# A fused decoder layer on eight cores: earlier tile loads, reciprocal roots ahead of the pool sums, the first decay moved into the second pass, gate products on VectorE and the squared decay on ScalarE

### Which function is being tuned?

```python
def rg_lru(x, h0, wa, ba, wx, bx, lam):
    bsz, s, _ = x.shape
    xh = x.reshape(bsz, s, N_LRU_HEADS, LRU_HEAD_DIM)
    r = jax.nn.sigmoid(jnp.einsum('bshi,hij->bshj', xh, wa).reshape(bsz, s, D_LRU) + ba)
    i = jax.nn.sigmoid(jnp.einsum('bshi,hij->bshj', xh, wx).reshape(bsz, s, D_LRU) + bx)
    log_a = -LRU_C * r.astype(jnp.float32) * jax.nn.softplus(-lam.astype(jnp.float32))
    a = jnp.exp(log_a)
    mult = jnp.sqrt(-jnp.expm1(2.0 * log_a))
    bterm = mult * (i * x).astype(jnp.float32)
    bterm = bterm.at[:, 0].add(a[:, 0] * h0.astype(jnp.float32))

    def combine(left, right):
        al, bl = left
        ar, br = right
        return al * ar, ar * bl + br

    _, h = lax.associative_scan(combine, (a, bterm), axis=1)
    return h.astype(x.dtype), h[:, -1].astype(h0.dtype)

...
def layer(x, lru_buf, h0, pool_buf, ffn_buf, start, ...):
    h = rmsnorm(x, norm1_g)
    z = jnp.einsum('bsd,de->bse', h, w_in)
    zx = z[..., :D_LRU]
    zg = z[..., D_LRU:2 * D_LRU]
    zp = z[..., 2 * D_LRU:]
    xc, new_lru_buf = causal_dwconv(zx, lru_buf, lru_conv_w, lru_conv_b)
    hl, h_last = rg_lru(xc, h0, lru_wa, lru_ba, lru_wx, lru_bx, lru_lambda)
    lru_out = hl * jax.nn.gelu(zg)
    pool_out, new_pool_buf = pool_mixer(zp, pool_buf, pool_w, pool_scale, start)
    mixed = jnp.concatenate([lru_out, pool_out], axis=-1)
    x = x + jnp.einsum('bse,ed->bsd', mixed, w_out)
    h2 = rmsnorm(x, norm2_g)
    ...
```

### What was edited?

- The loads of tiles 4 to 7 are issued once the second part of the input weights (the pool's) has landed, and no longer behind the third; the pool state is loaded behind them.
- In the first pass GpSimd computes all four reciprocal roots before the tree sums, and TensorE takes the transposes and the gates ahead of the gate projections. Tiles 6 and 7 use the buffers of the second norm.
- The decay of the first pass moves to ScalarE's list of the second pass, behind its convolution copies and ahead of its pool copies, with the root behind it.
- a^2 is a second exponential on ScalarE, with twice the scale and bias, instead of a product on GpSimd; the root stands right behind the decay and ahead of the first square of the second norm.
- The product with the gelu gate moves from GpSimd to VectorE, behind each pair of scans. The four operations on the feed-forward state move from GpSimd to VectorE, into the last pass, and their input is loaded one pass earlier.

```diff
--- before.py
+++ after.py
...
@@ -470,10 +474,10 @@
                 e.dma_start(out=stlc.rearrange("p a b c -> p (a b c)"), in_=stlc_d[:, :]).then_inc(s["in_stlc"], 16)
 
                 q.wait_ge(s["in_win1"], 16)
+                for j in N1_OF[1]:
+                    load_xa(j)
                 e.dma_start(out=stpool.rearrange("p a b c -> p (a b c)"), in_=stpool_d[:, :]).then_inc(s["in_stpool"], 16)
                 q.wait_ge(s["in_win2"], 16)
-                for j in N1_OF[1]:
-                    load_xa(j)
                 e.dma_start(out=sth.rearrange("p a b -> p (a b)"), in_=sth_d[:, :]).then_inc(s["in_sth"], 16)
                 e.dma_start(out=g2r, in_=g2r_d[:, :]).then_inc(s["in_g2"], 16)
                 for j in range(3):
...
@@ -494,7 +498,7 @@
                         turn_n1(j)
                     for j in ahead[2:]:
                         load_xa(j)
-                    if k == NSEG - 1:
+                    if k == NSEG - 2:
 
                         q.wait_ge(s["v_n1xn"], NTILES)
                         for r in range(2):
...
@@ -678,13 +651,10 @@
                             q.wait_ge(s["p_zh"], k - 1)
                         e.tensor_copy(out=zpe[k % 2][:, :, 0:15], in_=zpe[(k - 1) % 2][:, :, Lp:Lp + 15]).then_inc(s["p_zh"], 1)
                     if k == 0:
-                        rstd1(n1[0])
-                        half_sums(k, P_ORD[:1])
-                        rstd1(n1[1])
+                        for j in n1:
+                            rstd1(j)
                         e.dma_start(out=w_out_bf, in_=w_out_v[:, :, :]).then_inc(s["in_wout"], 16)
-                        half_sums(k, P_ORD[1:3])
-                        rstd1(n1[2])
-                        rstd1(n1[3])
+                        half_sums(k, P_ORD[:3])
                         q.wait_ge(s["in_stpool"], 16)
                         e.tensor_copy(out=zps[:, :, :, 0:15], in_=stpool).then_inc(s["p_set"], 1)
                         e.tensor_copy(out=opool[:, :, 1:17, 0:7], in_=stpool[:, :, :, 8:15]).then_inc(s["p_set"], 1)
...
@@ -697,9 +667,6 @@
                             rstd2(j)
                         for j in n1[2:]:
                             rstd1(j)
-                        for c in range(4):
-                            mix(k - 1, c)
-                    squares(k)
                     for j in (o[:-1] if k < NSEG - 1 else o):
                         rstd2(j)
                     if k == 2:
...
@@ -710,9 +677,6 @@
                     if k + 2 < NSEG:
                         for j in N1_OF[k + 2][:2]:
                             rstd1(j)
-                for c in range(4):
-                    mix(NSEG - 1, c)
-                state_terms()
                 o = O_OF[NSEG - 1]
                 gate_mult(0, 1)
                 rstd2(o[0])
...
@@ -896,15 +860,14 @@
                     if k == 0:
                         for c in P_ORD:
                             w_in_mm(k, 4 + c)
-                        w_in_mm(k, 8)
-                        w_in_mm(k, 9)
                         n1_turn(n1[0])
-                        w_in_mm(k, 10)
                         n1_turn(n1[1])
-                        w_in_mm(k, 11)
                         gates_mm(k)
                         n1_turn(n1[2])
+                        w_in_mm(k, 8)
                         n1_turn(n1[3])
+                        for i in range(9, 12):
+                            w_in_mm(k, i)
                         for c in P_ORD:
                             pool_mm(k, c)
                         continue
...
@@ -969,9 +932,11 @@
                     q.wait_ge(s["in_xa%d" % (j % 4)], 16 * (j // 4 + 1))
                     if j >= N1_PE + 2:
                         q.wait_ge(s["h1T%d" % (j % 2)], h1_landed(j - 2)[j % 2])
-                    elif j >= 2:
+                    elif j >= N1_PE:
+                        q.wait_ge(s["pe_n1"], j - 3)
+                    elif 2 <= j < 6:
                         q.wait_ge(s["pe_n1"], j - 1)
-                    act(xn1[j % 2], xa[:, j % 4, :], AF.Square, scale=1.0 / 32.0, accum_out=stat(0, j, 0)).then_inc(s["a_n1sq"], 1)
+                    act(xn1_of(j), xa[:, j % 4, :], AF.Square, scale=1.0 / 32.0, accum_out=stat(0, j, 0)).then_inc(s["a_n1sq"], 1)
 
                 def n1_out(j):
                     q.wait_ge(s["pe_n1"], j + 1)
...
@@ -982,6 +947,9 @@
                     q.wait_ge(s["v_x1"], j + 1)
                     if j >= 2:
                         q.wait_ge(s["h2T%d" % (j % 2)], 16 * (j // 2))
+                    else:
+
+                        q.wait_ge(s["pe_n1"], N1_PE - 1 + j)
                     act(xn2[j % 2], xb[j % 3], AF.Square, scale=1.0 / 32.0, accum_out=stat(1, j, 0)).then_inc(s["a_n2sq"], 1)
 
                 def conv_id(k, c):
...
@@ -1027,15 +995,24 @@
                         act(tr[c][:, 0:L], bank_of(("gate", k, c, "a"))[:, 0:L], AF.Tanh, scale=0.5, bias=dcol(D_HBA, c)).then_inc(s["a_tanh"], 1)
 
                 def decay(k):
+
                     L = seg_len(k)
+                    q.wait_ge(s["v_der"], 3)
                     for c in range(4):
                         q.wait_ge(s["a_tanh"], 8 * k + 2 * c + 2)
+                        if k > 0:
+                            q.wait_ge(s["v_mix"], 4 * (k - 1) + c + 1)
+                            q.wait_ge(s["v_oh"], 4 * (k - 1) + c + 1)
+                        else:
+
+                            q.wait_ge(s["p_tree"], 6)
+                        act(a2[c][:, 0:L], tr[c][:, 0:L], AF.Exp, scale=dcol(D_H2C, c), bias=dcol(D_H2C, c)).then_inc(s["a_exp"], 1)
                         act(tr[c][:, 0:L], tr[c][:, 0:L], AF.Exp, scale=dcol(D_HC, c), bias=dcol(D_HC, c)).then_inc(s["a_exp"], 1)
 
                 def root(k):
                     L = seg_len(k)
                     for c in range(4):
-                        q.wait_ge(s["p_a2"], 4 * k + c + 1)
+                        q.wait_ge(s["a_exp"], 8 * k + 2 * c + 1)
                         act(a2[c][:, 0:L], a2[c][:, 0:L], AF.Sqrt, scale=-1.0, bias=1.0).then_inc(s["a_sqrt"], 1)
 
                 def pool_out(k, c):
...
@@ -1078,33 +1055,34 @@
                     for c in range(4):
                         conv_id(k, c)
                     if k == 0:
-                        for c in P_ORD:
-                            zp_out(k, c)
+                        zp_out(k, P_ORD[0])
+                        zp_out(k, P_ORD[1])
                         n1_sq(n1[0])
+                        zp_out(k, P_ORD[2])
                         n1_sq(n1[1])
-                        gz_out(k, 0)
-                        gz_out(k, 1)
+                        zp_out(k, P_ORD[3])
+                        n1_sq(n1[2])
+                        n1_sq(n1[3])
                         n1_out(n1[0])
-                        n1_sq(n1[2])
-                        gz_out(k, 2)
                         n1_out(n1[1])
-                        n1_sq(n1[3])
-                        gz_out(k, 3)
                         gates(k)
                         n1_out(n1[2])
+                        gz_out(k, 0)
                         n1_out(n1[3])
-                        decay(k)
+                        for c in range(1, 4):
+                            gz_out(k, c)
                         n1_sq(N1_OF[2][0])
                         n1_sq(N1_OF[2][1])
                         for c in P_ORD:
                             pool_out(k, c)
                         continue
+                    if k == 1:
+                        decay(0)
+                        root(0)
                     for j in left[1:]:
                         n2_sq(j)
                     for c in P_ORD:
                         zp_out(k, c)
-                    if k == 1:
-                        root(0)
                     for j in n1[2:]:
                         n1_sq(j)
                     for c in P_ORD:
...
@@ -1113,8 +1091,8 @@
                     for c in range(4):
                         gz_out(k, c)
                     decay(k)
+                    root(k)
                     n2_sq(o[0])
-                    root(k)
                     n2_sq(o[1])
                     if k == NSEG - 1 or len(o) == 4:
                         n2_sq(o[2])
...
@@ -1252,6 +1232,25 @@
                         if k == 0:
                             e.tensor_copy(out=oh[:, c, 1:17], in_=as3(a2[c][:, P0:L])[:, :, LS - 1])
                         e.tensor_copy(out=oh[:, c, 0:1], in_=a2[c][:, Lp - 1:Lp]).then_inc(s["v_oh"], 1)
+                    for c in c2:
+
+                        q.wait_ge(s["pe_win"], 12 * (k + 1) + (4 if k + 1 < NSEG else 0))
+                        q.wait_ge(s["p_gap"], 1)
+                        q.wait_ge(s["a_gz"], 4 * k + c + 1)
+                        col = seg_col(k)
+                        e.tensor_tensor(out=H[:, c, col:col + L], in0=a2[c][:, 0:L], in1=gz[c][:, 0:L], op=ALU.mult).then_inc(s["v_mix"], 1)
+
+                def state_terms():
+
+                    q.wait_ge(s["in_stffn"], 16)
```

(45 more changed lines are left out.)

1 line of the change is left out of this document (removed).

### Where does the old version spend its time?

The page is one execution under the profiler, slowest core; times in us unless marked ns, Lnnn a source line. Parts: engine busy times, 40 slices in busy tenths (PEclk is TensorE's granted clock), DMA queues, the critical chain, the costliest instruction groups (busy, mean ns, idle before and its releaser), DMA issues.

```text
span 791.5 us, 11495 instructions; the slowest of 8 cores (785.0 to 791.5 us)
## 1 busy us (share of the span) xinstructions
PE 726.0 (92%) x3690; PEld 361.5 (46%) x3690; DVE 507.3 (64%) x760; ACT 370.7 (47%) x617; POOL 301.6 (38%) x316
## 2 busy tenths in 40 slices
PE   1778796897889999999999999999999999999995
PEld 1335342443444455555555555555555444444442
DVE  2346959686878888878878888888877042222222
ACT  3369674866565555555555555555554021101111
POOL 6046437554556545345344334344346011000000
PEclk9999898999979999999999999999999999999998
DMA  9979259562997315550551341241235833332321
GB/s 197 144 213 196 73 143 223 102 159 67 180 208 195 111 49 80 80 81 2 79 81 15 41 54 19 36 54 22 32 54 88 195 132 134 107 107 106 107 81 53
DMA packets 77212, 81.14 MB, mean 103 GB/s; under 512 B 31712, under 2 KB 61792, under 8 KB 77152
## 3 DMA queue, kind: packets, MB, share of 16 engines
q1 hardware_dynamic: 41424, 55.99, 25.6%
q0 software_dynamic: 35728, 24.42, 22.9%
HBM read 78.66 MB, written 19.32 MB: 124 GB/s over the span
## 4 chain that ended last, share of the span: by engine, by line
PE 77%; DVE 6%; DMA 5%; issue 5%; ACT 3%; POOL 2%; DVEq 0%; POOLq 0%; ACTq 0%; SPq 0%
PE ps L884 33%; PE ps L940 22%; PE ps L878 10%; PE ps L862 7%; PE ps L813 4%; DMA sb_arena<-w_in 4%; DVE sb_arena L1249 3%; ACT sb_arena L961 3%; POOL sb_arena L625 1%; DVE sb_arena L1231 1%; DVE sb_arena L1197 1%; DMA sb_xa<-xp 1%; ACT L961 1%; DMA sb_vecs<-vecs 1%; POOL sb_H L595 1%
## 5 line engine op out<-in xcount | busy, mean ns | idle before, releaser
L1329 DVE SCALAR_TENSOR_TENSOR sb_arena<-ps,sb_vecs,sb_arena 128x832 f32<-128x832 f32 (+4 forms) x384 | 284.5, 772 | 63.8 <-ACT sb_arena L961 53.7
L884 PE MATMUL ps<-sb_H,sb_xa 128*128 128x418 bf16 (+1 forms) x1536 | 274.6, 339 | 0.3 <-issue 0.3
L961 ACT ACTIVATE sb_arena<-ps,sb_vecs 128x832 f32<-128x832 f32 (+6 forms) x184 | 162.4, 892 | 167.5 <-PE ps L884 136.3
L884 PEld LDWEIGHTS ps<-sb_H,sb_xa 128*128 128x128 bf16 x1536 | 150.2, 98 | 122.8 <-issue 0.7
L650 POOL TENSOR_TENSOR sb_arena<-sb_arena 128x832 bf16<-128x832 f32 (+1 forms) x72 | 125.1, 1738 | 192.0 <-ACT sb_arena L961 156.6
L961 ACT ACTIVATE sb_arena<-sb_arena 128x832 f32<-128x832 f32 (+5 forms) x126 | 102.8, 831 | 184.7 <-DVE sb_arena L1384 157.2
L813 PE MATMUL ps<-sb_H,sb_arena 128*128 128x448 bf16 (+4 forms) x480 | 100.1, 372 | 9.2 <-ACT sb_arena L961 6.0
L562 POOL TENSOR_SCALAR sb_stats<-sb_stats 128x1 f32<-128x1 f32 x51 | 15.8, 311 | 228.1 <-ACT sb_arena L961 226.7
L878 PE MATMUL ps<-sb_H,sb_xa 128*128 128x512 bf16 x384 | 86.6, 379 | 0.0
L1384 DVE TENSOR_TENSOR sb_arena<-ps,sb_arena 128x1024 f32<-128x1024 f32 x17 | 20.8, 1223 | 92.3 <-PE ps L940 92.3
L940 PE MATMUL ps<-sb_arena 128*128 128x512 bf16 x340 | 78.9, 379 | 0.0
(11 more groups left out here) (84 smaller groups left out, 527.2 us busy)
## 6 DMA issues: line engine op xcount, KB each, us to landing
sb_xa<-ffn_up POOLq DMA_DIRECT2D x24, 512.0 KB, 7.9
x1s<-sb_arena SPq DMA_DIRECT2D x17, 512.0 KB, 5.4
sb_arena<-x1s SPq DMA_DIRECT2D x17, 512.0 KB, 4.2
y<-sb_arena SPq DMA_DIRECT2D x17, 512.0 KB, 2.9
sb_xa<-xp SPq DMA_DIRECT2D x16, 512.0 KB, 7.5
sb_arena<-xp SPq DMA_DIRECT2D x16, 512.0 KB, 5.0
sb_arena<-ffn_down POOLq DMA_DIRECT2D x5, 512.0 KB, 11.1
sb_arena<-w_in POOLq DMA_DIRECT2D x2, 1024.0 KB, 26.5
```

The lines of the kernel that those rows point to most:

```text
L884: ins = e.matmul(bk[:, SLOT_AT + n0 * i:SLOT_AT + n0 * i + UP_N[i]], lhsT=wt[:, kc, :], rhs=H[:, kc, c0 + n0 * i:c0 + n0 * i + UP_N[i]], s ...
L961: return e.activation(out=out, in_=in_, func=func, **kw)
L1329: e.scalar_tensor_tensor(out=o_, in0=i_, scalar=vcol(V_FCW, a * 48 + ch), in1=o_, op0=ALU.mult, op1=ALU.add).then_inc(s["v_ut"], 1)
```

### How long did it take before?

| what | value |
|---|---|
| time, median of 3 runs | 794.09 us (792.08 to 794.17) |
| the profiled execution's own time | 793.03 us |
| span of its slowest core, core 5 | 791.5 us |
| busy: TensorE | 726.0 us (92%) |
| busy: VectorE | 507.3 us (64%) |
| busy: ScalarE | 370.7 us (47%) |
| busy: GpSimd | 301.6 us (38%) |
| TensorE busy in the first 255 us | 198.1 us, the sum of six stretches of the window view |
| TensorE busy from 255 to 655 us | 399.67 us of 400 |

### Faster or slower?

The edit cost 2.2% of the run time.

The changed kernel takes 810.57 us (median of 4 runs, 808.04 to 813.74) against 793.09 us before: ratio 1.0224, 95% interval 1.0172 to 1.0275. In two of the four runs (813.02 and 813.74 us) two cores show a lower granted clock, 0.94 against 0.96 to 0.98 in the others, and the other two runs took 808.04 and 808.11 us, so that the median of all four overstates the loss by up to 2.5 us. The profiled execution took 808.04 us, and its slowest core, core 1, spans 806.5 us, 15.0 us more than core 5 in the profile of the kernel before.

The account below looks back on a forecast made before the run. Up to the first feed-forward product, chains of ScalarE, GpSimd and VectorE were taken to bound the passes, with TensorE waiting. Minus 3.5, plus 5, plus 4.5 gave plus 6 us, or 800 us; range 788 to 808.

Parts of the forecast that it names:

- The step that failed: From the second pass on: four further exponentials and roots ahead of the second norm's squares, net plus 1.5 us in each of three passes.
- this delay: Second norm, from the second pass on: its squares come about 6 us later; next transposes, residual adds and VectorE's taps hang on them.
- some relief: Behind the last scan: GpSimd's product (1.48 us) becomes one on VectorE, and the two engines get in each other's way less.
- The second pass's loss: Ahead of the copies of the pool's inputs: 10.6 us of added ScalarE work, 5 us of it counted as a loss.
- The first pass's gain: First pass: tiles 4 to 7 arrive earlier, idle time before the fifth transpose shrinks; second pass starts 3.5 us before 68.91 us.
- The limit that had been forecast: First pass: pool products still wait for GpSimd's trees and state copies, now behind all four rstd; gain taken as 3.5 us.

Follow-up runs that it names:

- run 52: No follow-up run: the words count 52 times that GpSimd's addition started inside VectorE's run of taps and casts, in traces of the changed kernel and six experiments.

### Why was the prediction right in direction and wrong in size?

The change made the kernel slower by 17.5 us (793.09 to 810.57 us, ratio 1.0224, interval 1.0172 to 1.0275); forecast were 800 us and a range up to 808. In the profiled executions the loss is 15.0 us (spans of 791.5 and 806.5 us).

- **Main cause.** From the second pass on ScalarE runs four more exponentials a pass (those that give a^2), and the roots, ahead of the first square of the second norm. With those two things undone (a^2 a product on GpSimd again, the square ahead of the roots) and all else as changed, the VectorE work included, the kernel took 793.6 us (ratio to before 1.0004, interval 0.9987 to 1.002). The chain is: square, reciprocal root on GpSimd, norm product on VectorE, transposing DMA, square of the third tile into the same buffer, its product, last residual add, and only then the next pass's taps. The sum of the first square came 11.6 us behind the start of the second pass's output projection instead of 6.3 us, and VectorE's waits for the second norm's reciprocal roots grew from 6.3 to 26.5 us.
- **The step that failed.** The prediction named this delay, at about 6 us, and its size in the second pass was near that (5.3 us). But it charged only a net 1.5 us for it in each of three passes, 4.5 us together: it set some relief against it, since the gate products leave GpSimd for VectorE, and did not follow the rest of the delay through the chain. Behind the start of the first output projection the profiled spans differ by 10.5 us, not 4.5: +2.6, -0.5 and +3.1 us in three stretches, +3.0 us in a fourth, where the last pass hands over to the feed-forward part, and +2.2 us behind it. Measured against the run with that part undone, the delay cost 4.2, 0.8, 6.0, 3.2 and 1.4 us, 15.7 us in all; with it undone these stretches are 5.2 us shorter than in the kernel before, so there was relief, whose source no run took apart, but the delay cost three times as much. The stretch that paid little projects three tiles, in which no residual add stands behind the third tile's product; the two dear ones project four. That this is why is read from VectorE's list, not from a run.
- **What the sum left out.** The hand-over was not in the forecast at all. The recurrence and the taps of the feed-forward part stand behind the same norm products in VectorE's list, so TensorE waited 5.01 us for them (0.36 us before), and then ran its next matmuls at a lower granted clock, 0.55 for 6.17 us. With ScalarE's part undone the wait was 2.02 us, with VectorE's added work undone instead 3.89 us: ScalarE's order is the larger share of it.
- **There was slack, but it was short.** With only the square put ahead of the roots the kernel took 796.93 us, with only the exponentials taken off ScalarE 798.59 us. Against the run with both undone (793.6 us) a delay of the square by 2.3 us cost 3.3 us, one of 3.2 us cost 5.0 us, and the full 5.8 us cost 17.0 us (the delays are those of the second pass). So the last 2.6 us of delay, which come in each of four passes, 10.4 us together, cost 12.0 us (9.4 us by the profiled spans), while the first ones cost much less. Where the slack lies was not measured.
- **The second pass's loss** was forecast at 5 us: the first pass's decay and roots keep ScalarE for 10.6 us ahead of the copies of the pool's inputs, and part of that was taken as slack. The stretch grew by 6.6 us, and TensorE's wait for the pool's tree sums was 10.1 us. With the first decay back in the first pass, and the rest as changed, this wait fell to 2.15 us, the output projection started 7 us earlier, and the time fell to 802.69 us. This step held, if a little short.
- **The first pass's gain** was forecast at 3.5 us and was 2.0 us. The earlier tiles did arrive, and the fifth transpose came 4.0 us earlier. But two gate projections, 16 matmuls, that had run ahead of it now ran behind it, about 3.5 us at the rate of the next ones (24 in 5.34 us), while TensorE idled 6.54 us ahead of the transpose. That idle time did not shrink because VectorE was busy with taps and casts up to 46.07 us, and its product then waited another 0.90 us for the first reciprocal root, which came late on GpSimd (see the last section). The limit that had been forecast, pool products that wait for GpSimd's sums, did not show: they started right behind the last gate projection.
- **VectorE's added work was no cause of the loss as a whole.** It has 12.1 us of products and 3.8 us of state terms more, by chance nearly the loss. With them back on GpSimd the kernel took 810.05 us, as changed; with them on VectorE and both parts of ScalarE's list undone (the order and the exponentials, and the first decay back in the first pass) it took 789.49 us (ratio 0.9955, interval 0.994 to 0.9971).
- **Still open.** What makes that last kernel 0.45% faster than the one before, the earlier first pass or the products on VectorE, was not run apart. Of the 4.5 us between the profiled spans 2.6 us lie in the first pass, where there is no gate product yet.

A rule that might have spoken for the new order: the Trainium skill, "ScalarE: Activation LUTs", section "Table sets: the hidden batching unit", advises to do all the exponentials together and then all the square roots. Here that saves no load: with only the order undone, so that the norm's square stands between them, the trace has the same single load of 1.28 us ahead of the roots, because the square needs none.

### What carries over to other kernels?

An engine with idle time (ScalarE was busy for 47% of the span) can still be where a chain turns: what matters is which instruction in its list starts the longest chain, and that one belongs ahead of work whose result is wanted a pass later. Before work is moved onto an engine, follow what stands behind it in that engine's list through buffers, transposes and other engines to the next stage, and count every stage where that chain ends last, the hand-over to the next phase too. And a delay is not priced by a fixed share: here the first 2 to 3 us cost 3 to 5 us over four passes, and what went beyond them was paid about in full over the passes.

### What did the hardware show beside this?

A tiny operation on GpSimd was held up for microseconds. The addition to one value per partition that starts the first reciprocal root took 3.24 us in the changed kernel, and 0.22 us for the next tile (GpSimd's timeline):

```profile
42.91 3.24 POOL L566 TENSOR_SCALAR sb_stats<-sb_stats 128x1 f32<-128x1 f32 x1 [20.69 <-ACT sb_arena L924]
...
46.95 0.22 POOL L566 TENSOR_SCALAR sb_stats<-sb_stats 128x1 f32<-128x1 f32 x1
```

It ended at 46.15 us, just as VectorE, busy without a gap from 41.5 us, ended its sample taps and casts (46.07 us):

```profile
41.50 3.23 DVE L1186 SCALAR_TENSOR_TENSOR sb_arena<-sb_arena,sb_vecs 128x128 f32<-128x128 f32 x12
44.64 1.43 DVE L1196 CAST sb_arena<-sb_arena 128x512 bf16<-128x512 f32 x4
46.97 1.28 DVE L1148 SCALAR_TENSOR_TENSOR sb_arena<-sb_xa,sb_stats,sb_arena 128x1024 bf16<-128x1024 f32 x1 [0.90 <-POOL sb_stats L568]
```

In the traces of the changed kernel and of the six experiments, eight cores each, this addition started inside VectorE's run 52 times and ended 0.07 to 0.09 us behind it every time, whether it took 0.37 or 4.26 us; the four times that it started behind the run it took 0.22 us. So it was held up until VectorE's run was over, though no run moved either of the two on purpose. This agrees in kind with the Trainium skill, "SBUF — State Buffer", section "SBUF: two separate sides", which describes a port pair that the two engines share and that one of them holds for a whole instruction. Here it was not one instruction but the rest of a run of sixteen, 3.2 us. The price was small: VectorE's product behind it waited 0.90 us.

The clock: behind the wait of 5.01 us at the hand-over the granted clock was 0.55 from 266.53 to 272.70 us, mostly the lower level of 1.2 GHz, and 1.00 in the 6.3 us behind (window view of the changed kernel):

```profile
266.53:272.70 6.17, 6.17 (x16) 2.21 (x17) 5.86 (x6) 2.93 (x3) 1.95 (x1) 0.55 0.32 88
272.70:279.00 6.30, 6.30 (x31) 2.86 (x30) 3.75 (x4) 3.12 (x6) 0.79 (x2) 1.00 0.22 87
```

Sixteen matmuls took 6.17 us there; in the kernel before, where TensorE came from 0.36 us of idle time, 32 of the same took 6.85 us at 1.00. So the lower clock cost an estimated 2.7 us (6.17 us less half of 6.85 us) beside the wait itself. The length of the wait alone does not decide it: with the exponentials alone undone the granted clock was 1.00 in the 2.67 us behind a wait of 3.02 us, and with the order alone undone it was 0.50 in the 2.80 us behind a wait of 2.45 us.
